# Block 1's transposes one tile later, and the rows of block 0 stored in halves

## The chip, the cores and the metric

The kernel runs on the 8 cores of one Trainium2 chip, the same program on each with its own share of the prompt. The metric is device time of the slowest core in microseconds. Engines are named TensorE (PE in the profile, its weight loads PEld), VectorE (DVE), ScalarE (ACT), GpSimd (POOL) and SyncE (SP), which here only issues transfers.

## The reference

One inference step of a decoder layer, d_model 1024, prompt of 2048 rows, 256 memory rows, 8 sample sequences of 4 rows. Its core, cut:

```python
h = rms_norm(x, pre_g);  z = h @ w_in
cb, cc, ch, cz, q, k, v, sz, mq, mz = split(z)
u = cc * ch
y_conv = cb * short_conv(u, conv_w) * silu(cz)            # 3 taps, 384 channels
y_swa  = swa_attention(q, k, v, sinks) * silu(sz)         # window 128, 6 heads, 2 kv heads, ALiBi, sink
y_mem  = mem_attention(mq, mk, mv) * silu(mz)             # 4 heads over 256 memory rows
y = concat(y_conv, y_swa, y_mem) @ w_out
out = x + rms_norm(y, post_g)
```

The same layer runs for the sample rows, whose keys and values come from caches. New convolution states, window keys and values, and memory keys and values are outputs too.

## The kernel before

Each core has 256 prompt rows (two blocks of 128, called block 0 and block 1), 128 rows ahead of them for the window, and 4 sample rows: 388 columns of h, features on the partitions. The input projection runs in tiles of 128 output features, `IN_TILES`, in the order V0 K0 Q0 Q1 Q2 Z0 Z1 Z2 M0 M1 Z3 Z4 CC0 CH0 CZ0 CB0 MK0 MK1 MV0 MV1 CC1 CH1 CZ1 CB1 CC2 CH2 CZ2 CB2 (numbers 0 to 27); then 8 output tiles follow. A tile is 24 matmuls: 8 slices of 128 features, each as three products of split numbers (`terms`, L526), since a float32 operand is split into a high part (ScalarE, `w_high`, L863) and a low part (VectorE for odd tiles, `w_low`, L1107, GpSimd for even ones, `split`, L437). Weights are loaded by SP well ahead; ScalarE converts a tile four places ahead (`HI_LEAD`), the low part is made three places ahead (`LO_LEAD`).

The rest is placed by tables of tile names (L108 to L112). Each engine walks the same list of tiles and does the small work that the tables hang on a tile, in the order of its own loop; every engine works strictly along its list and waits at semaphores. For the window attention of block i the tables say: scores behind tile `SWA_S[i]`, the transposes of the probabilities ("turn") behind `SWA_T[i]`, the product with the values behind `SWA_V[i]`.

- TensorE (L763 to L802): the tile, then mem_sums (behind CZ0), then scores, turn or values. `swa_turn` (L642) transposes 6 matrices `prob` in three pairs, each pair waiting for ScalarE's scaling (`sw_p`); `swa_values` (L649) waits for all three masked copies (`sw_pt`).
- VectorE (L1380 to L1441): evacuations of the tiles, `conv` (L1198) behind CH, `swa_pt` (L1245, the copies out of PSUM under the masks, L1250) at `SWA_T[i]`, `swa_y32_of` (L1254, the output rows `o_sum`) at `SWA_V[i]`.
- ScalarE (L1021 to L1085): `swa_y_hi` (L917) at `SWA_V[i]`. At CZ0 its list has `w_high` of tile 18, then the tanh of CZ0; at CB0 the scaled diagonal `m_diag` of the memory rows and conv_y's high part; `r_m` (L1058), which MV0 needs, follows at MK1.
- GpSimd (L486 to L508): `swa_y_lo` (L458) one tile after `SWA_V[i]`; at CB0 also `split(18)`, the power `rstd` of the memory rows (L498) and `conv_scale` (L466). VectorE's `conv_y` (L1210) waits for the latter, and the sample's `sample_max` follows it.

A projection tile writes one of three PSUM banks `pj` in turn and waits until the tile three places before is evacuated. At the end (`out_rows`, L1336) VectorE multiplies the output rows of each block by their gain, by `o_rstd` (a power on GpSimd), and adds the residual; SP stores them (L424 to L431). Block 0 is one instruction of 1024 columns and one store, block 1 two of 512 each. The sample rows come last.

Of the kernel before, what the change touches and what calls it, by code (L numbers as in the profile page):

```python
# [24 lines left out]
P = 128  # L25
D = 1024
# [4 lines left out]
NBLK = OWN // P  # L31
# [73 lines left out]
        EVAC[_name] = len(EVAC) + 1  # L105


SWA_S, SWA_T, SWA_V = ["Z0", "Z3"], ["M0", "CC0"], ["M1", "CH0"]  # L108
MEM_S, MEM_T, MEM_V = ["CC1", "CC2"], ["CZ1", "CZ2"], ["CB1", "CB2"]
M_AT = {"Z2": (0,), "M0": (1, 2), "M1": (3, 4), "Z3": (5,), "Z4": (6, 7)}  # L110
V_TURN, M_COLS, M_SPREAD, MK_SPLIT = "Q2", "CZ0", "MK0", "MV0"
# [3 lines left out]
LAST_COLS = [slice(0, D // 2), slice(D // 2, D)]  # L115
# [30 lines left out]
def layer(nc, xt_d, mt_d, x_rows, weights, bias_d, masks_d, post_g, small_d, cache_d,  # L146
          ck_old, cv_old,
          y_prompt, y_sample, conv_e, k_p, v_p, mk_p, mv_p, k_old, k_new, v_old, v_new):
    with ExitStack() as ctx:
# [3 lines left out]
        def sem(name):  # L153
            return ctx.enter_context(nc.semaphore(name))

        def sems(names):
            return [sem(n) for n in names.split()]
# [4 lines left out]
        def shared(end, at, buffers):  # L162

            out = []
            for name, shape, *dt in buffers:
                out.append(nc.alloc_sbuf_tensor_at(name, shape, *(dt or [F32]), offset=at))
                at += -(-int(np.prod(shape[1:])) * 4 // 32) * 32
            assert at <= end, (buffers, at, end)
            return out
# [25 lines left out]
        o_nat, o_nat_s, small = shared(nc.sbuf_base, m_at, [  # L195
            ("o_nat", [P, NBLK, D]), ("o_nat_s", [P, SG]), ("small", [P, 2 * SG + P])])
# [105 lines left out]
        out_done, s_tiles, o_squares, o_gained, o_means, o_rstds, y_rows = sems(  # L302
            "out_done s_tiles o_squares o_gained o_means o_rstds y_rows")
        s_sums, s_mean, s_rstd, s_rows = sems("s_sums s_mean s_rstd s_rows")
        stored = sem("stored")
# [16 lines left out]
        def wait_split(eng, n, half):  # L322

            pool, count = split_of(n, half)
            eng.wait_ge(pool_split if pool else vec_split, count)

        def ring_place(n):

            return n if n < EARLY[0] else n - len(EARLY)

        def raw_of(n):

            late = n - (N_TILES - LATE)
            if late >= 0:
                return late_raw[late], late_loaded[late], 16
            if n in EARLY:
                return early_raw[n - EARLY[0]], early_loaded[n - EARLY[0]], 16
            at = ring_place(n)
            return w_raw[at % RAW], w_loaded[at % RAW], (at // RAW + 1) * 16

        def wait_loaded(eng, n):
            _, loaded, count = raw_of(n)
            eng.wait_ge(loaded, count)
# [8 lines left out]
        def halves(n):  # L352
            return [slice(h * D // 2, (h + 1) * D // 2) for h in range(2)]
# [8 lines left out]
        @block.sync  # L362
        def _(sp):
            def load_w(n):
                raw, loaded, _ = raw_of(n)
                if n >= N_TILES - LATE:

                    sp.wait_ge(proj_done, N_IN)
                elif n > EARLY[-1]:
                    at = ring_place(n) - RAW  # L370
                    wait_split(sp, at if at < EARLY[0] else at + len(EARLY), 1)
                sp.dma_start(raw[:], weights[n]).then_inc(loaded, 16)

            def load_x(i):
                start, end = X_PIECES[i]
                part = slice(TAB + start * NT if start else 0, TAB + end * NT)
                sp.dma_start(x_g[:, part], xt_d[:, part]).then_inc(xt_loaded[i], 16)  # L377

            def load_half(n, half):
                part = halves(n)[half]  # L380
                signal = w_loaded[n] if half else half_loaded[n]
                sp.dma_start(w_raw[n][:, part], weights[n][:, part]).then_inc(signal, 16)


            load_half(0, 0)
            load_x(0)
            load_half(1, 0)
            load_x(1)
            load_x(2)
            load_half(0, 1)  # L390
            load_half(2, 0)
            load_half(1, 1)
            load_x(3)
            load_x(4)
            load_half(2, 1)
            load_w(3)
            sp.dma_start(masks[:], masks_d).then_inc(ident_loaded, 16)
            for n in range(4, 13):
                load_w(n)

            wait_split(sp, 6, 1)
            wait_split(sp, 7, 1)
            for h in range(2):
                sp.dma_start(m_t[:, h * KT // 2:(h + 1) * KT // 2, :], mt_d[h]).then_inc(mt_loaded[h], 16)
            for n in range(13, N_TILES - LATE):
                load_w(n)
            sp.dma_start(k_old, ck_old).then_inc(stored, 16)
            sp.dma_start(v_old, cv_old).then_inc(stored, 16)
            sp.wait_ge(evacuated, EVAC["K0"])
            sp.dma_start(k_p, k_sb[:, SAMPLE - W:SAMPLE]).then_inc(stored, 16)  # L410
            sp.dma_start(k_new, k_sb[:, SAMPLE:NT]).then_inc(stored, 16)
            sp.wait_ge(v_ready, 1)
            sp.dma_start(v_p, v_sb[:, NBLK, :, :]).then_inc(stored, 16)
            sp.dma_start(v_new, vn_s[:]).then_inc(stored, 16)
            sp.wait_ge(evacuated, EVAC["MK1"])
            sp.dma_start(mk_p, mk_sb[:, :, 0:NM // NCORES]).then_inc(stored, 16)
            sp.wait_ge(mv_ready, 2)
            sp.dma_start(mv_p, mv_sb[0:NM // NCORES, 0, :]).then_inc(stored, 16)
            for n in range(N_TILES - LATE, N_TILES):
                load_w(n)  # L420
            sp.wait_ge(ends_made, 1)
            sp.dma_start(conv_e, ends[:]).then_inc(stored, 16)

            sp.wait_ge(y_rows, 1)  # L424
            sp.dma_start(y_prompt[0:P, :], o_nat[:, 0, :]).then_inc(stored, 16)
            for i, cols in enumerate(LAST_COLS):
                sp.wait_ge(y_rows, NBLK + i)
                sp.dma_start(y_prompt[P:2 * P, cols], o_nat[:, 1, cols]).then_inc(stored, 16)
            sp.wait_ge(s_rows, 1)
            sp.dma_start(y_sample, o_nat_s[:]).then_inc(stored, 16)  # L430
            sp.wait_ge(stored, (11 + len(LAST_COLS)) * 16)  # L431

        @block.gpsimd
        def _(pool):
# [87 lines left out]
        def _(pe):  # L522
# [8 lines left out]
            def two_heads(products):  # L531


                passes = [((qh, kh), (qh, kl), (ql, kh)) for _, qh, ql, kh, kl in products]
                for i in range(3):
                    last = [mm(out, *passes[e][i], i == 0, i == 2) for e, (out, *_) in enumerate(products)]
                return last
# [563 lines left out]
        def _(dve):  # L1101
# [234 lines left out]
            def out_rows(b):  # L1336

                first = 2 * b
                for h in range(2):
                    cols = slice(h * FH, (h + 1) * FH)  # L1340

                    dve.wait_ge(o_squares, first + h + 1)
                    if h:
                        dve.scalar_tensor_tensor(out=o_mean[:, b:b + 1], in0=o_parts[:, b, 0:1], scalar=o_parts[:, b, 1:2],  # L1344
                                                 in1=eps[:], op0=ALU.add, op1=ALU.add).then_inc(o_means, 1)
                    dve.tensor_tensor(o_nat[:, b, cols], out_banks[b, h][:], g_post[:, cols], ALU.mult).then_inc(o_gained, 1)  # L1346
                dve.wait_ge(o_rstds, b + 1)
                dve.wait_ge(o_gained, 2 * b + 2)
                for cols in LAST_COLS if b else [slice(0, D)]:
                    dve.scalar_tensor_tensor(out=o_nat[:, b, cols], in0=o_nat[:, b, cols], scalar=o_rstd[:, b:b + 1],  # L1350
                                             in1=res[:, b, cols], op0=ALU.mult, op1=ALU.add).then_inc(y_rows, 1)

# [89 lines left out]
            for n in range(N_IN + LO_LEAD, N_TILES):  # L1442
                if n in VEC_TILES:
                    w_low(n)
            dve.wait_ge(post_loaded, 3 * 16)
            out_rows(0)
            out_rows(1)
            sample_rows()

# [132 lines left out]
```

## Time and profile before

| | |
|---|---|
| median of 3 runs | 159.48 us (151.65, 159.48, 165.35) |
| profiled execution | 151.0 us |
| its span on the slowest core (core 6) | 149.2 us |
| spans of the eight cores | 147.7 to 149.2 us |
| TensorE busy | 139.4 us, 93% |
| VectorE, ScalarE, GpSimd busy | 88.2, 92.4, 78.6 us |

The span runs from the first to the last instruction of a core; the profiled execution's own time lies 1.8 us above it. Times in the rows are counted from the span's start, per core. A row of a timeline merges instructions of one kind that follow each other; the bracket at its end says how long the engine stood idle before it and what released it. The chain of waits is followed back from the last instruction.

### The profile page before, as it was taken

Reading aid. Unit: us, or ns where it says so; the run is one execution under the profiler, and the core shown is the slowest. Engines: PE = TensorE matmul, PEld = TensorE weight load, DVE = VectorE, ACT = ScalarE, POOL = GpSimd, SP = SyncE. Lnnn points to the kernel's source line nnn. Section 1 sums busy time; section 2 is a strip of 40 time slices with the busy share of each in tenths; the row PEclk is TensorE's granted clock in tenths of the full one; section 3 lists DMA queues with packets and bytes.
Section 4 is the critical chain, followed back from the end, with each engine's and each line's share of the span. In section 5 each row is a group of like instructions: output and inputs, shape, how many; then the busy total and the mean of one; then the engine's idle time right before and its main releaser. Section 6 shows DMA issues by size and latency. Waiting matters only on the chain.

```text
span 149.2 us, 2888 instructions; the slowest of 8 cores (147.7 to 149.2 us)
## 1 busy us (share of the span) xinstructions
PE 139.4 (93%) x1058; PEld 126.1 (85%) x1058; DVE 88.2 (59%) x202; ACT 92.4 (62%) x212; POOL 78.6 (53%) x102
## 2 busy tenths in 40 slices
PE   7968799999999998799999999999999999999980
PEld 7857799999998997689999999998999786888740
DVE  0629964467959579697646814775187434300682
ACT  3349958998999999962449342863489267000530
POOL 2002518187469798184979937066823889700111
PEclk9999999999999999779999999999999999999997
DMA  4999999970999723746363519999900064000044
GB/s 116 210 311 265 314 345 350 334 282 16 299 359 353 239 85 92 244 165 209 125 206 96 192 31 299 174 294 303 343 8 0 0 261 162 4 0 0 0 161 155
DMA packets 9317, 27.62 MB, mean 185 GB/s; under 512 B 1556, under 2 KB 2360, under 8 KB 9304
## 3 DMA queue, kind: packets, MB, share of 16 engines
q1 hardware_dynamic: 8312, 23.25, 48.1%
q10 hardware_dynamic: 992, 4.20, 9.9%
q8 instruction: 8, 0.13, 0.4%
q14 instruction: 5, 0.04, 0.1%
HBM read 26.05 MB, written 1.51 MB: 185 GB/s over the span
## 4 chain that ended last, share of the span: by engine, by line
PE 77%; DMA 5%; DVE 5%; ACT 4%; issue 3%; POOL 2%; SPq 1%; POOLq 0%; ACTq 0%; DVEq 0%
PE pj L524 44%; PE pa L524 31%; DMA x_g<-in_xt 5%; DVE s_sb L1232 2%; POOL w_lo L444 1%; PE pa L681 1%; ACT w_hi L831 1%; DVE w_lo L1105 1%; DVE o_nat L1350 1%; ACT pa L844 1%; DVE o_nat L1346 1%; ACT h_hi L831 1%; PE pa L646 1%; ACT prob L831 1%; SPq L377 1%
## 5 line engine op out<-in xcount | busy, mean ns | idle before, releaser
L444 POOL TENSOR_TENSOR w_lo<-w_raw,w_hi 128x256 fp32r<-128x256 f32 x56 | 50.4, 930 | 34.1 <-ACT w_hi L831 34.1
L524 PE MATMUL pj<-h_hi,w_hi 128*128 128x260 f32 (+2 forms) x176 | 53.0, 301 | 3.0 <-DVE h_lo L1120 1.9
L524 PE MATMUL pj<-h_lo,w_hi 128*128 128x260 f32 (+2 forms) x176 | 51.5, 292 | 0.0
L524 PE MATMUL pj<-h_hi,w_lo 128*128 128x260 f32 (+2 forms) x176 | 51.3, 292 | 0.0
L524 PEld LDWEIGHTS pj<-h_hi,w_hi 128*128 128x128 f32 x176 | 33.8, 192 | 5.4 <-DVE h_lo L1120 2.2
L524 PEld LDWEIGHTS pj<-h_hi,w_lo 128*128 128x128 f32 x176 | 33.9, 193 | 0.0
L524 PEld LDWEIGHTS pj<-h_lo,w_hi 128*128 128x128 f32 x176 | 33.8, 192 | 0.0
L831 ACT ACTIVATE w_hi<-w_raw 128x1024 fp32r<-128x1024 f32 (+1 forms) x31 | 30.2, 981 | 0.8 <-DMA w_raw<-in_weights 0.8
L1105 DVE TENSOR_TENSOR w_lo<-w_raw,w_hi 128x1024 fp32r<-128x1024 f32 (+1 forms) x19 | 21.5, 1140 | 0.9 <-ACT w_hi L831 0.8
L524 PE MATMUL pa<-w_hi,y_hi 128*128 128x512 f32 x32 | 12.7, 397 | 0.0
L524 PE MATMUL pa<-w_lo,y_hi 128*128 128x512 f32 x32 | 12.5, 390 | 0.0
L524 PE MATMUL pa<-w_hi,y_lo 128*128 128x512 f32 x32 | 12.5, 389 | 0.0
L957 ACT ACTIVATE o_nat<-pa 128x512 f32<-128x512 f32 x4 | 2.4, 598 | 13.6 <-PE pa L524 13.6
L449 POOL TENSOR_TENSOR o_rstd<-o_mean,neg_half 128x1 f32<-128x1 f32 x3 | 1.6, 544 | 15.4 <-DVE o_mean L1344 13.0
L456 POOL TENSOR_TENSOR m_lo<-m_t,m_hi 128x256 fp32r<-128x256 f32 x8 | 6.0, 751 | 6.8 <-ACT m_t L831 6.8
L1346 DVE TENSOR_TENSOR o_nat<-pa,g_post 128x512 f32<-128x512 f32 x4 | 2.7, 687 | 10.6 <-ACT o_nat L957 10.6
L444 POOL TENSOR_TENSOR w_lo<-early_raw,w_hi 128x256 fp32r<-128x256 f32 x8 | 5.7, 738 | 4.7 <-ACT w_hi L831 4.7
L524 PE MATMUL pa<-ones 128*128 128x128 f32 x44 | 7.0, 319 | 1.1 <-DVE ones L1363 1.1
L831 ACT ACTIVATE h_hi<-x_g 128x388 fp32r<-128x388 f32 x8 | 4.6, 609 | 5.0 <-DMA x_g<-in_xt 5.0
L524 PEld LDWEIGHTS pa<-w_hi,y_hi 128*128 128x128 f32 x32 | 6.0, 188 | 2.0 <-issue 0.8
L524 PEld LDWEIGHTS pa<-ones 128*128 128x128 f32 x44 | 6.7, 233 | 1.1 <-DVE ones L1363 1.1
L524 PEld LDWEIGHTS pa<-w_hi,y_lo 128*128 128x128 f32 x32 | 6.0, 188 | 1.3
(205 smaller groups left out, 279.9 us busy)
## 6 DMA issues: line engine op xcount, KB each, us to landing
w_raw<-in_weights SPq DMA_DIRECT2D x26, 512.0 KB, 6.4
early_raw<-in_weights SPq DMA_DIRECT2D x4, 512.0 KB, 17.3
w_raw<-in_weights SPq DMA_DIRECT2D x6, 256.0 KB, 8.0
bias<-in_bias ACTq DMA_DIRECT2D x2, 768.0 KB, 9.3
late_raw<-in_weights SPq DMA_DIRECT2D x3, 512.0 KB, 5.7
x_g<-in_xt SPq DMA_DIRECT2D x3, 388.0 KB, 8.7
m_t<-in_mt SPq DMA_DIRECT2D x2, 512.0 KB, 6.8
res<-in_x_rows ACTq DMA_DIRECT2D x1, 1024.0 KB, 14.7
```

Of the source, the lines that this page charges most:

```text
L377: sp.dma_start(x_g[:, part], xt_d[:, part]).then_inc(xt_loaded[i], 16)
L444: last = pool.tensor_tensor(w_lo[slot][:, cols], raw[:, cols], w_hi[slot][:, cols].bitcast(F32), ALU.subtract)
L449: pool.tensor_tensor(out, of, neg_half[:, 0:n], ALU.pow).then_inc(signal, 1)
L456: return pool.tensor_tensor(out, whole, high.bitcast(F32), ALU.subtract)
L524: return pe.matmul(out, lhsT, rhs, start=start, stop=stop)
L646: last = pe.transpose(pa[a][:, e * P:(e + 1) * P], prob[:, 2 * a + e, 0:P], ident)
L681: last = pe.transpose(pa[3 + hh][:, (2 * kt + tb) * P:(2 * kt + tb + 1) * P], mprob[:, 2 * hh + tb, kt * P:(kt + 1) * P], ident)
L831: return act.activation(out, in_, ACT.Copy, scale=scale)
L957: act.activation(out, bank[:, 0:n], ACT.Square, scale=D ** -0.5, accum_out=part).then_inc(o_squares, 1)
L1105: return dve.tensor_tensor(out, whole, high.bitcast(F32), ALU.subtract)
L1232: last = dve.tensor_tensor_reduce(out=s_sb[:, h, 0:2 * W], in0=pa[a][:, e * 2 * W:(e + 1) * 2 * W], in1=bias[:, h, :], scale=-1.0, scalar= ...
L1346: dve.tensor_tensor(o_nat[:, b, cols], out_banks[b, h][:], g_post[:, cols], ALU.mult).then_inc(o_gained, 1)
```

## The change

Block 1's probabilities are turned behind CH0 instead of CC0, and multiplied with the values behind CZ0 instead of CH0. Because each engine hangs its part on the same names, the masked copies, the output rows and their high and low parts move too. The last multiplication of block 0's rows is cut in two halves of 512 columns, each stored when it is ready.

```diff
--- before.py
+++ after.py
@@ -105,7 +105,7 @@
         EVAC[_name] = len(EVAC) + 1
 
 
-SWA_S, SWA_T, SWA_V = ["Z0", "Z3"], ["M0", "CC0"], ["M1", "CH0"]
+SWA_S, SWA_T, SWA_V = ["Z0", "Z3"], ["M0", "CH0"], ["M1", "CZ0"]
 MEM_S, MEM_T, MEM_V = ["CC1", "CC2"], ["CZ1", "CZ2"], ["CB1", "CB2"]
 M_AT = {"Z2": (0,), "M0": (1, 2), "M1": (3, 4), "Z3": (5,), "Z4": (6, 7)}
 V_TURN, M_COLS, M_SPREAD, MK_SPLIT = "Q2", "CZ0", "MK0", "MV0"
@@ -421,14 +421,13 @@
             sp.wait_ge(ends_made, 1)
             sp.dma_start(conv_e, ends[:]).then_inc(stored, 16)
 
-            sp.wait_ge(y_rows, 1)
-            sp.dma_start(y_prompt[0:P, :], o_nat[:, 0, :]).then_inc(stored, 16)
-            for i, cols in enumerate(LAST_COLS):
-                sp.wait_ge(y_rows, NBLK + i)
-                sp.dma_start(y_prompt[P:2 * P, cols], o_nat[:, 1, cols]).then_inc(stored, 16)
+            for b in range(NBLK):
+                for i, cols in enumerate(LAST_COLS):
+                    sp.wait_ge(y_rows, 2 * b + i + 1)
+                    sp.dma_start(y_prompt[b * P:(b + 1) * P, cols], o_nat[:, b, cols]).then_inc(stored, 16)
             sp.wait_ge(s_rows, 1)
             sp.dma_start(y_sample, o_nat_s[:]).then_inc(stored, 16)
-            sp.wait_ge(stored, (11 + len(LAST_COLS)) * 16)
+            sp.wait_ge(stored, (10 + NBLK * len(LAST_COLS)) * 16)
 
         @block.gpsimd
         def _(pool):
@@ -1346,7 +1345,7 @@
                     dve.tensor_tensor(o_nat[:, b, cols], out_banks[b, h][:], g_post[:, cols], ALU.mult).then_inc(o_gained, 1)
                 dve.wait_ge(o_rstds, b + 1)
                 dve.wait_ge(o_gained, 2 * b + 2)
-                for cols in LAST_COLS if b else [slice(0, D)]:
+                for cols in LAST_COLS:
                     dve.scalar_tensor_tensor(out=o_nat[:, b, cols], in0=o_nat[:, b, cols], scalar=o_rstd[:, b:b + 1],
                                              in1=res[:, b, cols], op0=ALU.mult, op1=ALU.add).then_inc(y_rows, 1)
```

VectorE from CC0's evacuation on, before (pt are block 1's masked copies, u_buf and c_t CH0's evacuation and convolution, o_sum block 1's output rows):

```order
L1182 TENSOR_TENSOR cc_t<-pj,r_x 128x262
L1250 TENSOR_TENSOR pt<-pa,masks 128x2x256 x2
L1250 TENSOR_TENSOR pt<-pa,masks 128x2x2x128
L1105 TENSOR_TENSOR w_lo<-w_raw,w_hi 128x1024
L1137 TENSOR_TENSOR msq_sum<-msq_sum,pa 128x256 x2
L1187 TENSOR_TENSOR u_buf<-pj,cc_t 128x258
L1188 COPY u_buf<-x_g 128x2
L1189 TENSOR_TENSOR u_buf<-pj,cc_t 128x4
L1205 TENSOR_SCALAR c_t<-u_buf,x_g 128x262
L1208 SCALAR_TENSOR_TENSOR c_t<-u_buf,x_g,c_t 128x262 x2
L1262 SCALAR_TENSOR_TENSOR o_sum<-pa,gate 128x3x64 x2
L1154 TENSOR_TENSOR pj<-pj,r_x 128x260
```

and now:

```order
L1181 TENSOR_TENSOR cc_t<-pj,r_x 128x262
L1104 TENSOR_TENSOR w_lo<-w_raw,w_hi 128x1024
L1136 TENSOR_TENSOR msq_sum<-msq_sum,pa 128x256 x2
L1186 TENSOR_TENSOR u_buf<-pj,cc_t 128x258
L1187 COPY u_buf<-x_g 128x2
L1188 TENSOR_TENSOR u_buf<-pj,cc_t 128x4
L1204 TENSOR_SCALAR c_t<-u_buf,x_g 128x262
L1207 SCALAR_TENSOR_TENSOR c_t<-u_buf,x_g,c_t 128x262 x2
L1249 TENSOR_TENSOR pt<-pa,masks 128x2x256 x2
L1249 TENSOR_TENSOR pt<-pa,masks 128x2x2x128
L1153 TENSOR_TENSOR pj<-pj,r_x 128x260
L1261 SCALAR_TENSOR_TENSOR o_sum<-pa,gate 128x3x64 x2
```

The three copies pt moved from ahead of tile 15's split (w_lo) to behind the convolution, and CZ0's normalization (pj) stands ahead of o_sum.

GpSimd ahead of and behind the power rstd of the memory rows, before (the y_lo that reads o_sum is block 1's, g_t is conv_scale):

```order
L456 TENSOR_TENSOR m_lo<-m_t,m_hi 128x256 x3
L444 TENSOR_TENSOR w_lo<-w_raw,w_hi 128x256 x4
L456 TENSOR_TENSOR y_lo<-o_sum,y_hi 128x3x128
L444 TENSOR_TENSOR w_lo<-w_raw,w_hi 128x256 x4
L449 TENSOR_TENSOR rstd<-mean,neg_half 128x2
L469 TENSOR_TENSOR g_t<-g_t,r_x 128x260
L456 TENSOR_TENSOR y_lo<-cy_t,y_hi 128x256
L444 TENSOR_TENSOR w_lo<-w_raw,w_hi 128x256 x16
```

and now:

```order
L455 TENSOR_TENSOR m_lo<-m_t,m_hi 128x256 x3
L443 TENSOR_TENSOR w_lo<-w_raw,w_hi 128x256 x8
L448 TENSOR_TENSOR rstd<-mean,neg_half 128x2
L455 TENSOR_TENSOR y_lo<-o_sum,y_hi 128x3x128
L468 TENSOR_TENSOR g_t<-g_t,r_x 128x260
L455 TENSOR_TENSOR y_lo<-cy_t,y_hi 128x256
L443 TENSOR_TENSOR w_lo<-w_raw,w_hi 128x256 x16
```

The y_lo that stood between the splits of tiles 16 and 18 now stands between rstd and g_t.

## Rows read from the trace of the kernel before

**Rows 1.** Slowest two cores: us from first to last instruction, mean granted TensorE clock.

```profile
core 3: 148.8 us, clock 0.997
...
core 6: 149.2 us, clock 0.982
```

**Rows 2.** TensorE's timeline, core 6: start us, us, instruction, idle before and its releaser.

```profile
58.78 0.28 PE L524 MATMUL pj<-h_hi,w_lo 128*128 128x262 f32 x1
...
60.34 1.61 PE L646 MATMUL pa<-masks,prob 128*128 128x128 f32 x6 [1.28 <-ACT prob L831]
...
66.31 1.36 PE L524 MATMUL pa<-pt,v_sb 128*64 128x192 f32 x16
```

**Rows 3.** Busy time per engine (us, count), granted clock, DMA share and GB/s, core 6.

```profile
62.00:63.00 1.00, 1.00 (x7) 1.00 (x6) 1.00 (x3) 1.00 (x3) 0.09 (x1) 0.50 0.67 189
```

**Rows 4.** Chain that ended last, core 6: start us, us, what.

```profile
43.92 0.65 PE pa L646 x6
...
61.95 4.44 PE pj L524 x24
...
67.67 3.08 PE pj L524 x24
...
70.75 0.34 PE pa L524 x4
...
71.09 2.99 PE pj L524 x24
...
81.27 2.96 PE pa L524 x24
```

**Rows 5.** The same chain in core 0.

```profile
60.99 2.92 PE pj L524 x24
...
79.09 0.84 issue
...
79.93 3.11 PE pa L524 x24
```

**Rows 6.** VectorE's timeline, core 6, from the Z3 gate to block 1's output rows.

```profile
57.88 0.42 DVE L1177 SCALAR_TENSOR_TENSOR gate<-tanh_t,pj 128x260 f32<-128x260 f32 x1
...
61.76 0.42 DVE L1177 SCALAR_TENSOR_TENSOR gate<-tanh_t,pj 128x260 f32<-128x260 f32 x1 [1.12 <-ACT tanh_t L899]
...
62.44 1.88 DVE L1250 TENSOR_TENSOR pt<-pa,masks 128x512 f32<-128x512 f32 x3
...
64.23 1.60 DVE L1105 TENSOR_TENSOR w_lo<-w_raw,w_hi 128x1024 fp32r<-128x1024 f32 x1
...
66.61 0.42 DVE L1187 TENSOR_TENSOR u_buf<-pj,cc_t 128x258 f32<-128x258 f32 x1
...
69.28 0.62 DVE L1262 SCALAR_TENSOR_TENSOR o_sum<-pa,gate 128x192 f32<-128x192 f32 x2
```

**Rows 7.** VectorE's timeline, core 0: block 1's output rows.

```profile
68.34 0.61 DVE L1262 SCALAR_TENSOR_TENSOR o_sum<-pa,gate 128x192 f32<-128x192 f32 x2
```

**Rows 8.** VectorE's timeline, core 6: the mean of the memory rows and conv_y.

```profile
74.53 0.15 DVE L1334 TENSOR_SCALAR mean<-pa 128x2 f32<-128x2 f32 x1
...
76.70 0.16 DVE L1216 SCALAR_TENSOR_TENSOR y_s<-g_t,cb_t 128x4 f32<-128x4 f32 x1 [2.02 <-POOL g_t L469]
```

**Rows 9.** GpSimd's timeline, core 6: block 1's y_lo, rstd, conv_scale.

```profile
70.53 1.01 POOL L456 TENSOR_TENSOR y_lo<-o_sum,y_hi 128x384 fp32r<-128x384 f32 x1 [1.99 <-ACT y_hi L831]
...
75.25 0.71 POOL L449 TENSOR_TENSOR rstd<-mean,neg_half 128x2 f32<-128x2 f32 x1
...
75.92 0.74 POOL L469 TENSOR_TENSOR g_t<-g_t,r_x 128x260 f32<-128x260 f32 x1
```

**Rows 10.** VectorE's timeline at the end, core 6.

```profile
140.92 1.28 DVE L1350 SCALAR_TENSOR_TENSOR o_nat<-o_nat,o_rstd,res 128x1024 f32<-128x1024 f32 x1
...
143.64 1.41 DVE L1350 SCALAR_TENSOR_TENSOR o_nat<-o_nat,o_rstd,res 128x512 f32<-128x512 f32 x2
...
145.76 0.16 DVE L1356 TENSOR_SCALAR o_mean<-pj 128x1 f32<-128x1 f32 x1 [0.70 <-PE pj L524]
```

## The prediction

> **What bounds the kernel now.** I read the spans of the cores first: core 6 is the slowest with 149.2 us, core 3 next with 148.8 us [rows 1]. The profiled execution took 151.0 us, so 1.8 us lie around the span. I sum against that 151.0. The three runs shown (151.65, 159.48, 165.35) have a median 8 us higher, and no row explains that; the profiled execution stands nearest the lowest, and the forecast is for an execution like these two.
>
> Then TensorE's timeline around the moved step, for its one real stall. Behind CC0 (last matmul 58.78 + 0.28 = 59.06) TensorE waits for ScalarE's probabilities; the six transposes start at 60.34 and the next stage at 61.95 [rows 2, 4]. Where the probabilities were ready, six transposes took 0.65 us [rows 4]. The stall costs 61.95 - 59.06 - 0.65 = 2.24 us.
>
> Third, the granted clock: right behind that stall core 6 shows 0.50 (1.2 instead of 2.4 GHz) [rows 3], and CH0's 24 matmuls take 4.44 us [rows 4] against 2.92 us in core 0 [rows 5]: 1.52 us. Four cores (1, 5, 6, 7) pay this, four (0, 2, 3, 4) do not, after the same stall.
>
> Fourth, the chains behind it. In core 6 TensorE works without a gap from CB0 (71.09) on; MV0 starts at 81.27 and the rest is TensorE work to its last tile [rows 4]. In core 0 there is a gap of 0.84 us just before MV0, which starts at 79.93 [rows 5]; the other three cores that kept their clock show the same 0.84. So the cores that kept the clock gave part of it back: another chain limits MV0. It is VectorE's. In core 6 VectorE runs without a gap from the Z4 gate at 61.76 through block 1's masked copies (62.44), tile 15's split (64.23), the evacuation of CH0 (from 66.61) and the convolution to block 1's output rows o_sum at 69.28 [rows 6]. Measured from that o_sum, MV0 comes 81.27 - 69.28 = 11.99 us later in core 6 and 79.93 - 68.34 = 11.59 us in core 0 [rows 4, 5, 7].
>
> **The change part by part.** Nothing is computed that was not computed before, but for one VectorE row and one store.
>
> *The turn behind CH0.* TensorE goes from CC0 at 59.06 straight into CH0. The Z3 gate that frees its bank ends at 57.88 + 0.42 = 58.30 [rows 6], and its low weights stand ahead of that gate on VectorE's list. At 2.92 us [rows 5] CH0 ends at 61.98, after the probabilities (the old turn, which waited for them, was over at 61.95 [rows 4]), so six transposes take 0.65 and CZ0 runs 62.63 to 65.71 (3.08 [rows 4]). The Z4 gate that frees its bank ends at 62.18 [rows 6]. mem_sums adds 0.34 [rows 4]: TensorE stands at 66.05 before the values.
>
> *What the values wait for.* They need the three masked copies pt. On VectorE's list these now stand behind tile 15's split, the two square sums, CH0's evacuation and the convolution. None of that waits for anything new: CH0 is done at 61.98 and is evacuated only after the split. The list from 61.76 holds the same instructions as before in another order, so pt ends where o_sum used to begin, at 69.28. TensorE then stands from 66.05 to about 69.43 (0.15 for the end of the last copy and the signal, estimated from pt's 1.88 against the 1.79 to the next row [rows 6]): **a gap of 3.4 us with nothing in it, in place of 2.24 us of stall**. The values take 1.36 [rows 2, 4], and CB0 starts at 70.79, 0.30 earlier than 71.09 in core 6. In core 0 it would be 68.34 + 0.15 + 1.36 = 69.85, which is later than before. What TensorE saves before CZ0 it waits away behind it.
>
> *GpSimd.* Block 1's y_lo moves from before tile 18's split to between rstd and conv_scale. The split starts earlier, which buys nothing, because rstd waits for VectorE's mean. y_lo (1.01 [rows 9]) now delays conv_scale, for which VectorE's conv_y waits, and behind that sample_max, sample_exp and r_m, which MV0 needs. From CB0's end to MV0: mean at 74.53 against CB0's end 74.08 (71.09 + 2.99), 0.45, and 0.20 to rstd (0.15 for the mean and 0.05 to hand over); rstd 0.67 (75.25 to 75.92); y_lo 1.01; conv_scale 0.78 (75.92 to 76.70); conv_y to MV0 81.27 - 76.70 = 4.57 [rows 4, 8, 9]. Together 7.68 us. TensorE's own work over that stretch was 81.27 - 74.08 = 7.19, so this chain ends last.
>
> *ScalarE and SP.* ScalarE's wait before y_hi moves behind tile 18's conversion and CZ0's tanh; it holds up neither. The weight loads of SP keep their order and their releasing splits move by less than a tile's time. I cost both at nothing; their cover is the whole tile that each weight is loaded ahead.
>
> *The rows of block 0.* One VectorE row of 1.28 us becomes two that took 1.41 for block 1 [rows 10]: 0.13 us more. Behind block 1's rows VectorE stands 0.70 us waiting for TensorE's sample sum [rows 10], which hides it; without that cover it would cost 0.13. SP issues one store more, the first earlier; the end is set by the last small store, whose position is unchanged. I take 0, bounds -0.1 to +0.2.
>
> **The sum.** At full clock CB0 ends at 70.79 + 2.99 = 73.78 in core 6 and MV0 starts at 81.46, **0.19 us later** than before; in core 0 at 69.85 + 2.99 + 7.68 = 80.52, **0.59 us later**. The price of the new gap in clock is not shown by any row; its bounds are nothing (cores 0, 2, 3, 4 after the old stall) and 1.52 us per core (the others). I take 1.52 for the slowest core: the old stall was broken by three pairs of transposes and still lowered the clock in four of eight cores, the new one is longer and unbroken. The old clock loss in core 6 does not repay it, because VectorE's list hid all but 0.4 us (11.99 against 11.59). So core 6 loses 0.19 + 1.52 = 1.71 and reaches 150.9; core 3, taken like core 0, loses 0.59 + 1.52 = 2.11 and reaches 150.9. With the 1.8 around the span: **152.7 us**, 1.1% above 151.0.
>
> The Trainium skill ("TensorE: Matmul & The Clock Gate", What's actually happening) says that "the default state is throttled, and activity releases the throttle", so an engine that stands still is led back to the low clock. This speaks against the change: by that rule each core pays the 1.52, where by the rows alone half may. The slowest of eight cores comes out at 152.7 either way, unless all escape. The trace agrees as far as 0.50 behind the old stall shows it.
>
> **The rivals.**
> 1. *The gap without the clock.* TensorE waits the 3.4 us but no slow core falls to 1.2 GHz. For it: four cores kept the clock last time. Against: all that matter must. Cores 6 and 3 end at 149.4 both: 151.2 us. This is "not slower" for any measurement. Chance 0.17.
> 2. *The gap closes.* Faster: if the copies were done when mem_sums is (66.05), values would follow, CB0 would end at 66.05 + 1.36 + 2.99 = 70.40 and MV0 start at 78.08, 3.2 us earlier: 147.8 us. This decides at 66.05; VectorE would have to shed 3.2 us of a list of 7.5 us (61.76 to 69.28) that shows no idle time [rows 6]. Chance 0.05.
> 3. *A second loss.* The clock stays low into sample_scores and MK0, or y_lo and the splits of VectorE and GpSimd slow each other (tile 15's split took 1.60), and a further 1.5 us are lost before MV0: 154.2 us or more. Chance 0.13.
> 4. *Nothing changes,* since the table of places might not reach all engines. The order of the instructions shows the moves on TensorE, VectorE, ScalarE and GpSimd, so this is excluded.
>
> **How the numbers follow.** The forecast holds 0.65, the rivals 0.17, 0.05 and 0.13. A measurement of this kernel can tell about 2% from no change, 3.0 us. The forecast (+1.7) and the first rival (+0.2) lie within it, the second rival is just beyond on the fast side, the third on the slow side. With something for sizes I have wrong: faster 0.06, same 0.79, slower 0.15. The range goes from 150.4 (the first rival with VectorE's list 0.8 shorter) to 154.3 (the third rival), and leaves out the second.
>
> **What the profile will show.** Right: no wait for prob at the turn; TensorE idle about 3.4 us before the values, released by VectorE's pt; a granted clock near 0.5 in CB0 on most cores; MV0 1.7 to 2.1 us later; y_lo between rstd and g_t on GpSimd; the tail as before. The forecast is wrong if VectorE's pt ends well before 69.28, if the clock stays at 1.00 behind the gap in cores 3 and 6, or if TensorE has slack behind MV0 that takes the delay in.

## The result, and the profile after

The changed kernel took 155.19 us (median of six runs) beside 152.05 us of the kernel before: ratio **1.0194 [1.0122, 1.0267]**. (Ratios, here and below, leave out executions in which the cores of a die were disturbed; without them the two medians here are 154.95 and 151.91 us.) The forecast was 152.7 us in a range of 150.4 to 154.3, or 1.011 against its own base of 151.0: the direction was right, and the loss too small. The profiled execution took 155.44 us. Its spans, where [rows 1] had 148.8 and 149.2:

```profile
core 0: 150.9 us, clock 0.970
...
core 3: 152.6 us, clock 0.973
core 4: 153.6 us, clock 0.978
...
core 6: 151.1 us, clock 0.970
```

All eight cores now show a clock of 0.970 to 0.989; before, four stood at 0.992 to 0.999. Core 0, which had kept its clock before, shows why. Its chain of waits (start us, us, what), to be held against [rows 4, 5]:

```profile
66.56 1.89 DVE pt L1249 x3
68.45 0.04 issue
68.49 2.39 PE pa L523 x16
70.89 4.36 PE pj L523 x24
75.24 0.83 PE pa L523 x7
...
79.57 2.87 PE pj L523 x24
82.44 0.34 issue
82.78 1.30 PE pa L523 x9
```

The masked copies pt end at 68.45, the values start at 68.49 and take 2.39 us where they took 1.36 [rows 2], and CB0 takes 4.36 where it took 2.99 [rows 4]; MV0 starts at 82.78, where it was 79.93 [rows 5]. TensorE's timeline of that core has the transposes without any wait, and the wait where the forecast put it:

```profile
60.87 0.81 PE L645 MATMUL pa<-masks,prob 128*128 128x128 f32 x6
...
64.40 0.50 PE L523 MATMUL pa<-ones,msq_sum 128*128 128x1 f32 x4
68.49 2.39 PE L523 MATMUL pa<-pt,v_sb 128*64 128x192 f32 x16 [3.59 <-DVE pt L1249]
```

And the stretches of that core (columns as in [rows 3], the clock stands before the DMA share): CZ0's end and the gap, the values, CB0 in two parts, what follows.

```profile
64.00:68.40 4.40, 0.90 (x9) 0.82 (x7) 4.29 (x9) 1.82 (x2) 4.40 (x6) 0.83 0.45 156
68.50:70.80 2.30, 2.30 (x16) 1.06 (x16) 0.28 (x1) 0.39 (x1) 1.46 (x3) 0.50 0.51 199
70.90:73.00 2.10, 2.10 (x10) 2.10 (x11) 2.05 (x4) 1.39 (x2) 0.00 (x0) 0.50 0.00 0
73.00:75.20 2.20, 2.20 (x17) 2.06 (x16) 0.04 (x1) 0.08 (x1) 0.00 (x0) 0.84 0.58 182
75.30:82.00 6.70, 6.70 (x56) 6.23 (x56) 3.55 (x11) 3.73 (x10) 4.81 (x5) 1.00 0.25 92
```

In core 0 the clock falls inside the gap (0.83 over it), is at 0.50 through the whole of the values and most of CB0, and is back at 1.00 from the sample's scores on. It did not fall at that point everywhere: in core 5 the values still ran at full speed, and the whole price lies in CB0 (its chain):

```profile
69.49 1.36 PE pa L523 x16
70.85 4.61 PE pj L523 x24
```

Core 3, the slowest of those that started on time, is worse off (its chain):

```profile
69.65 2.40 PE pa L523 x16
72.05 4.92 PE pj L523 x24
...
84.50 3.11 PE pa L523 x24
```

VectorE's list in core 6, to be held against [rows 6]: the same instructions, no stall between them, and pt at the place that o_sum had.

```profile
61.77 1.22 DVE L1104 TENSOR_TENSOR w_lo<-w_raw,w_hi 128x1024 fp32r<-128x1024 f32 x1
62.90 0.94 DVE L1136 TENSOR_TENSOR msq_sum<-msq_sum,pa 128x256 f32<-128x256 f32 x2
...
66.85 1.87 DVE L1249 TENSOR_TENSOR pt<-pa,masks 128x512 f32<-128x512 f32 x3
68.65 0.42 DVE L1153 TENSOR_TENSOR pj<-pj,r_x 128x260 f32<-128x260 f32 x1
71.24 0.62 DVE L1261 SCALAR_TENSOR_TENSOR o_sum<-pa,gate 128x192 f32<-128x192 f32 x2 [2.17 <-PE pa L523]
```

MV0 starts 1.8 to 3.5 us later than before on the eight cores, counted from block 0's transposes; the forecast had 1.7 to 2.1. Behind MV0 nothing changed: from its start to the end of the span it is 68.1 to 68.3 us in the eight cores, 68.1 to 68.2 before.

### The profile page after: what moved, and what is told of

The parts are those of the page before. It is cut to its first block, busy times and chain, and to the rows that moved or that the text cites. A ratio compares the mean times of both kernels' runs of the same rounds, so it can differ in the third digit from the quotient of the medians.

```text
span 153.6 us, 2890 instructions; the slowest of 8 cores (150.6 to 153.6 us)
## 1 busy us (share of the span) xinstructions
PE 140.6 (92%) x1058; PEld 127.1 (83%) x1058; DVE 87.6 (57%) x203; ACT 92.6 (60%) x212; POOL 76.5 (50%) x102
## 4 chain that ended last, share of the span: by engine, by line
PE 65%; DVE 9%; issue 4%; ACT 3%; POOLq 0%; POOL 0%; ACTq 0%; DVEq 0%
PE pj L523 33%; PE pa L523 29%; DVE w_lo L1104 2%; DVE s_sb L1231 1%; DVE pt L1249 1%; PE pa L680 1%; DVE o_nat L1349 1%; DVE o_nat L1345 1%; ACT diag L830 1%; DVE c_t L1207 1%; DVE c_t L1204 1%; DVE msq_sum L1136 0%; ACT o_nat L956 0%; PE pa L645 0%; ACT prob L830 0%
## 5 line engine op out<-in xcount | busy, mean ns | idle before, releaser
L443 POOL TENSOR_TENSOR w_lo<-w_raw,w_hi 128x256 fp32r<-128x256 f32 x56 | 47.7, 882 | 34.4 <-ACT w_hi L830 34.4
L523 PEld LDWEIGHTS pj<-h_hi,w_lo 128*128 128x128 f32 x176 | 33.4, 190 | 0.0
L1104 DVE TENSOR_TENSOR w_lo<-w_raw,w_hi 128x1024 fp32r<-128x1024 f32 (+1 forms) x19 | 20.3, 1077 | 1.4 <-ACT w_hi L830 1.4
L455 POOL TENSOR_TENSOR m_lo<-m_t,m_hi 128x256 fp32r<-128x256 f32 x8 | 6.5, 823 | 6.4 <-ACT m_t L830 6.4
```

The costliest lines, as they stand in the source:

```text
L443: last = pool.tensor_tensor(w_lo[slot][:, cols], raw[:, cols], w_hi[slot][:, cols].bitcast(F32), ALU.subtract)
L455: return pool.tensor_tensor(out, whole, high.bitcast(F32), ALU.subtract)
L523: return pe.matmul(out, lhsT, rhs, start=start, stop=stop)
L1104: return dve.tensor_tensor(out, whole, high.bitcast(F32), ALU.subtract)
```

## The experiments

One distance serves all of them: from the start of block 0's transposes to the start of MV0, per core, by TensorE's timeline. It is 37.14 to 37.47 us before (mean 37.28) and 39.12 to 40.65 after (mean 39.71). The line numbers of kernels made from the changed one are one lower than before's (in e4 and e7, behind the line that they add, they are before's again).

### The two halves of the change apart

The changed kernel with the old table, so that only block 0's rows differ; and the kernel before with the new table.

```diff
 # e1_stores_only, from the changed kernel
-SWA_S, SWA_T, SWA_V = ["Z0", "Z3"], ["M0", "CH0"], ["M1", "CZ0"]
+SWA_S, SWA_T, SWA_V = ["Z0", "Z3"], ["M0", "CC0"], ["M1", "CH0"]
 # e2_tables_only, from the kernel before
-SWA_S, SWA_T, SWA_V = ["Z0", "Z3"], ["M0", "CC0"], ["M1", "CH0"]
+SWA_S, SWA_T, SWA_V = ["Z0", "Z3"], ["M0", "CH0"], ["M1", "CZ0"]
```

> The kernel before with only the rows of block 0 cut in two instructions and two stores; the tables of places as before. Theory (all of the loss lies in the moved transposes and values): ratio to before 1.00, within 0.3%; TensorE's stall behind CC0 and MV0's start as before; one more VectorE row of about 0.13 us ahead of a 0.6 us wait. Rival (the stores cost something): ratio 1.005 to 1.02, the end of the span later against TensorE's last tile.

> The kernel before with only the tables changed: transposes behind CH0, values behind CZ0, one store for block 0. Theory: the whole loss is here, ratio 1.015 to 1.025; TensorE idle 3.6 us before the values, CB0 4.3 us or more on most cores, MV0 2 to 3 us later counted from block 0's transposes. Rival (the stores are part of it): ratio 1.005 to 1.012.

The stores alone: ratio 0.9964 [0.9908, 1.002], MV0 at 37.11 to 37.49. The table alone: 153.88 us, 1.0128 [1.0042, 1.0215], MV0 at 39.17 to 40.61 and an idle of 3.57 to 3.70 us ahead of the values. This ratio lies between the two expectations, below the theory's 1.015 and just above the rival's 1.012, and CB0 took 4.3 us or more on two cores only. On the cores the loss is nevertheless that of the changed kernel (MV0 at 39.5 in the mean, 39.7 there), and e1 shows none: the loss is the table's.

### Is it the clock or the place?

First the gap of the changed kernel was filled with matmuls that nothing reads: 28, and later 14, behind the memory sums.

```diff
                 if name == M_COLS:
                     mem_sums()
+                    keep_warm(28)      # e4_gap_warm;  14 in e7_gap_warm14
```

> The changed kernel with 28 matmuls of ones on ones (unused results, about 3.1 us) on TensorE behind mem_sums, inside the wait for the masked copies; nothing else moved. Theory (of the loss, 2 to 3 us are the clock that falls in the gap, and the wait itself costs about 0.2 to 0.6): values 1.3 us, CB0 3.0 to 3.1 us, granted clock 1.00; MV0 12.0 to 12.2 us behind the end of the copies instead of 14.3; ratio 1.000 to 1.006. Rival (the wait itself costs, the clock little): ratio 1.015 to 1.02.

> The changed kernel, with 14 matmuls that nothing reads behind the memory sums (28 of them took 6.4 us, so 14 take about 3.2 us, inside the gap of 3.6). Theory (the clock price is what stands above the forecast's full-clock sum): the clock is 0.97 or more from CZ0 to CB0 on all cores, values 1.3 us, CB0 3.08, MV0 12.0 us behind the start of the values on every core, MV0 37.5 to 37.9 us behind block 0's transposes against 37.28 in the kernel before and 39.71 in the changed one; ratio to the kernel before 1.000 to 1.007. Rival (the clock is not it: the added matmuls or a late chain cost the same): MV0 at 39 or more, ratio 1.014 to 1.022.

e4 missed its ratio: 1.0165 [1.009, 1.0241]. The 28 matmuls took 6.50 us instead of the 3.1 expected, more than the gap holds, and the values waited for them rather than for VectorE. For the clock it answers all the same; TensorE's timeline of core 0 (each of these matmuls leaves two records):

```profile
64.89 6.50 PE L523 MATMUL pa<-ones 128*128 128x128 f32 x56
71.32 1.36 PE L523 MATMUL pa<-pt,v_sb 128*64 128x192 f32 x16
```

The values are back at 1.36 us, CB0 is 3.08 or 3.09 on all cores, and from the values' start to MV0 it is 11.97 to 11.99 us on all eight, against 13.40 to 14.85 in the changed kernel. So the clock cost **1.43 to 2.88 us per core** there, 2.0 in the mean. With 14 matmuls, which fit, the chain of core 2 reads:

```profile
67.00 1.89 DVE pt L1250 x3
68.89 0.04 issue
68.93 1.36 PE pa L523 x16
70.29 3.07 PE pj L523 x24
...
80.56 0.33 issue
80.89 3.11 PE pa L523 x24
```

MV0 comes 37.67 to 37.76 us behind the transposes, ratio 1.0024 [0.9982, 1.0066]. So the later place of the values by itself costs 0.4 us in the mean (37.71 against 37.28), which the times don't tell from nothing; the other 2.0 us that the changed kernel loses are the clock.

### The changed kernel again

> The changed kernel once more, unaltered, to stand beside the others of this set. Theory (a loss of about 2.5 us on every core): ratio 1.013 to 1.021, MV0 39.1 to 40.7 us behind block 0's transposes, values 2.0 to 2.4 us and CB0 3.4 to 5.0 us. Rival (part of the loss was one core's late start in one execution): ratio 1.005 to 1.012.

An exact copy: 153.88 us beside 151.86, ratio 1.0127 [1.0051, 1.0202], at the lower end of the theory's range (1.013 to 1.021); MV0 at 39.14 to 40.60. The loss on the cores is the same as in the first result (means 39.61 and 39.71); the 155.19 us of that result hold something more, which is taken up below.

### The gap closed: the copies where they were

The changed kernel, but VectorE makes block 1's copies behind CC0, as the kernel before did; TensorE keeps its new places. That is the second rival's case ("the gap closes").

```diff
-                    if name == SWA_T[i]:
+                    if name == ("M0", "CC0")[i]:
                         swa_pt(i)
```

> The changed kernel with one thing put back: on VectorE the three masked copies of block 1 stand where they stood before, right behind CC0's evacuation and ahead of tile 15's split. Theory (VectorE's list makes TensorE wait): TensorE idle under 0.3 us before the values, granted clock 1.00 through CB0, CB0 starts about 3.5 us earlier than before; MV0 then about 2 us earlier than before, limited by VectorE's and GpSimd's chain behind CB0; ratio 0.98 to 0.99. Rival (GpSimd's y_lo ahead of conv_scale is what costs): MV0 no earlier than before, ratio 1.00 to 1.01. Rival (values behind CZ0 are too late in any case): ratio as of the changed kernel, 1.02.

Faster than the kernel before, but by less than expected: 150.91 us, 0.9917 [0.9872, 0.9962], just outside the theory's 0.98 to 0.99. VectorE is late for something else now. TensorE's timeline of core 0, and its chain:

```profile
66.35 0.58 PE L523 MATMUL pa<-ones,msq_sum 128*128 128x1 f32 x4 [1.31 <-DVE msq_sum L1136]
```

```profile
66.35 1.86 PE pa L523 x20
68.22 4.61 PE pj L523 x24
```

The memory sums wait 1.31 us here, 1.29 to 1.43 in the eight cores, for the square sums that VectorE makes behind tile 15's split. Behind that wait the clock fell on four of the eight cores (CB0 3.83 to 4.61 us there, 3.07 to 3.08 on the others), and these four had not all waited longer than the rest. On those four MV0 stands at 37.05 to 37.20, on the others at 36.04 to 36.12 with 0.87 us of idle ahead of it.

So the memory sums were moved behind the values as well:

```diff
                 if name == M_COLS:
-                    mem_sums()      # stood ahead of swa_values(i), now behind it
```

> The changed kernel with two places altered: VectorE's masked copies of block 1 stand behind CC0 again (as in the kernel e3_copies_first), and TensorE's memory sums stand behind block 1's values instead of ahead of them. Theory (what loses time is TensorE's wait in this stretch, which also lowers the clock; in e3 it was the 1.31 us before the memory sums): with the sums behind the values nothing on TensorE waits more than 0.3 us between CZ0 and CB0, the granted clock is 0.97 or more there on all cores and CB0 takes 3.06 us on all eight (e3: 3.8 to 4.6 on four). MV0 is then limited on every core by VectorE's mean behind tile 17's split, 36.0 to 36.2 us behind block 0's transposes, and TensorE idles about 0.9 us before MV0. Ratio to the kernel before 0.980 to 0.992. Rival (the clock falls in this stretch on some cores whether TensorE waits or not): CB0 over 3.8 us on about four cores again, MV0 at 37.1 on these, ratio 0.990 to 0.996 as e3.

MV0 came to 36.09 to 36.12 on all eight cores, as expected, and the wait ahead of the sums was gone. The ratio was outside what either theory gave: 0.9979 [0.9931, 1.0027]. The time saved collects ahead of MV0, and the clock falls there. The chain of core 0:

```profile
77.23 1.78 issue
79.01 4.39 PE pa L523 x24
```

MV0 takes 4.39 us instead of 3.11 in core 0, and core 1 does the same (from MV0 to the end 69.5 and 69.6 us, elsewhere 68.1). Two slow cores of eight are enough, since the slowest is the time. (CB0's step of 3.46 us in this kernel is no clock: the sample's scores wait 0.34 us for o_sum.)

### What holds MV0

On top of e5, GpSimd's y_lo of block 1 stands behind conv_scale, and VectorE's low half of weight 17 behind the mean (the places where they stood are left out below).

```diff
 # GpSimd
+                if name[:2] == "CB":
+                    conv_scale(int(name[2]))
                 for i in range(NBLK):
                     if name == after(SWA_V[i]):
                         swa_y_lo(i)
 # VectorE, behind the mean
                     m_stats()
+                    w_low(17)
```

> As e5_sums_behind_values, and the chain from VectorE's mean to MV0 is shortened in two places: GpSimd's low half of block 1's values is made behind conv_scale rather than ahead of it, and VectorE's low half of weight 17 is made behind the mean rather than ahead of it. Theory (with the gap gone, VectorE's late mean and GpSimd's y_lo are what holds MV0): the split takes 1.5 us off the mean and y_lo 1.0 us off conv_scale, until TensorE's own work is the bound: MV0 33.7 to 34.8 us behind block 0's transposes, ratio 0.968 to 0.982. Rival (weight 17 then comes late for its tile, or another operand of sample_exp is as late): MV0 at 35 to 36, or a wait of TensorE at the tile that uses weight 17, ratio 0.98 to 0.992.

0.9908 [0.9861, 0.9954], MV0 at 35.57 to 35.64: 0.5 us earlier than in e5 where 1.3 to 2.4 were expected, so the rival. Three lines say why. GpSimd, then ScalarE, both in core 2:

```profile
70.70 1.70 POOL L448 TENSOR_TENSOR rstd<-mean,neg_half 128x2 f32<-128x2 f32 x1
```

```profile
76.96 1.04 ACT L830 ACTIVATE w_hi<-w_raw 128x1024 fp32r<-128x1024 f32 x1
77.91 0.36 ACT L830 ACTIVATE r_m<-pa 128x256 f32<-128x256 f32 x1
```

The power rstd takes 1.70 us instead of 0.71, since VectorE's split of weight 17 (70.38 to 71.82) now runs beside it. And TensorE's MV0 starts at 78.36, when r_m is made: r_m stands on ScalarE's list behind sample_exp and a weight split of 1.04 us, though TensorE's part of it was ready at 74.15. What the slower power delays reaches MV0 through this place of r_m alone: in e9, below, it still takes 1.69 us and TensorE no longer waits. So r_m was made one tile earlier:

```diff
-                if name == after(M_SPREAD):    # stood behind w_high and sample_exp
+                if name == M_SPREAD:           # now ahead of both
                     act.wait_ge(m_spread, 1)
                     copy(r_m[:], pa[4][:, NM:2 * NM]).then_inc(m_kept, 1)
```

> As e6_chain_short, and ScalarE copies r_m (which TensorE's MV0 waits for) one tile earlier: ahead of the weight split and of sample_exp, not behind both. Theory (in e6 the 1.35 us that TensorE idles before MV0 are ScalarE's place for r_m, behind sample_exp and a weight split of 1.04 us, and no longer the chain from the mean): no idle over 0.1 us before MV0, MV0 34.2 to 34.4 us behind block 0's transposes (e6: 35.6), clock 0.99 or more, span behind MV0 as before (68.0 to 68.3), ratio 0.979 to 0.985. Rival (the rest cannot start earlier: the weights of the tiles behind, or the sample's transposes behind MV0, come no sooner): MV0 at 34.3 but the span behind it 69 or more, ratio 0.988 to 0.994.

> The kernel of e9_rm_early once more, unaltered, for a tighter interval. Theory (a gain of 3.1 us on every core): ratio 0.975 to 0.984, MV0 34.0 to 34.3 us behind block 0's transposes on all cores, clock 0.99 or more. Rival (the gain was in part the few runs of the kernel before that it stood beside): ratio 0.985 to 0.992.

0.9764 [0.9657, 0.987] and, again, 0.9739 [0.9637, 0.9841]; 149.08 and 149.50 us. MV0 at 34.09 to 34.17 on all sixteen cores of the two profiles, 3.2 us earlier than before. Both ratios lie just under the ranges expected, and both intervals rest on few runs of the kernel before (two and three); what the cores show, 3.2 of 151.9 us or 0.979, lies inside both. TensorE in core 2 of e9 has no idle left around MV0, which starts at 77.77 (stretches, columns as above):

```profile
71.00:74.00 3.00, 3.00 (x28) 2.59 (x27) 1.72 (x4) 1.71 (x4) 3.00 (x4) 1.00 0.16 66
74.00:77.00 3.00, 3.00 (x26) 2.95 (x25) 2.85 (x8) 1.65 (x5) 1.74 (x3) 1.00 0.68 212
77.00:80.00 3.00, 3.00 (x27) 3.00 (x27) 2.93 (x8) 3.00 (x9) 2.91 (x4) 1.00 0.62 182
```

**This kernel beats both.** It keeps the moved transposes and values, and of the gaps only the 0.34 us are left that the sample's scores wait for o_sum, as in e5.

Last, the two edits at r_m apart, each put on the changed kernel alone (the diffs are those above), to test the forecast's y_lo step:

> The changed kernel, with GpSimd's low half of block 1's values behind conv_scale instead of ahead of it. Theory (the forecast's chain: y_lo's 1.01 us on GpSimd ends last before MV0): conv_y comes 1.0 us earlier, the 0.34 us that TensorE idles before MV0 go on every core, and no more than that. Rival (the wait before MV0 is set by ScalarE's list, not by y_lo): the 0.34 stay. Ratio 1.010 to 1.018 either way.

> The changed kernel, with ScalarE's copy of r_m one tile earlier, as in e9_rm_early, and nothing else altered. Theory (y_lo's chain ends at r_m only because r_m stands behind sample_exp and a weight split): the 0.34 us before MV0 go on every core with y_lo left where it is. Rival (y_lo's chain reaches MV0 another way): the 0.34 stay. Ratio 1.010 to 1.018 either way.

From CB0's end to MV0 it is 7.60 us in core 0 of the changed kernel, 7.44 with y_lo behind and 7.11 with r_m early; the idle ahead of MV0 is 0.34 to 0.35, 0.16 to 0.18, and none. Neither theory holds whole for y_lo: taking 1.0 us from ahead of conv_scale gave 0.17. VectorE's timeline of e10 shows where the rest went, and GpSimd's what ran beside it:

```profile
77.47 0.96 DVE L1215 SCALAR_TENSOR_TENSOR y_s<-g_t,cb_t 128x4 f32<-128x4 f32 x1 [1.54 <-POOL g_t L468]
```

```profile
77.39 1.02 POOL L455 TENSOR_TENSOR y_lo<-o_sum,y_hi 128x384 fp32r<-128x384 f32 x1
```

y_s, four columns, took 0.96 us where the changed kernel has 0.16: it ends at 78.43, when y_lo does (78.41). The step went from GpSimd's list into VectorE's. The ratio of e11 is 1.0142 [1.0016, 1.0267]; e10 had too few runs for one.

## Why the prediction missed, step by step

- **The stall at the turn goes; TensorE runs into CH0 without a gap.** Right (no wait at 60.87).
- **pt ends where o_sum began.** Right. Core 0 was to start its values at 68.49 and did; core 6 was to start them at 69.43 and, counted from its own transposes, was 0.1 later. The gap is 3.57 to 3.70 us, forecast 3.4. Part of the fit is luck: in core 6 tile 15's split took 0.40 us less than before, and the convolution behind it 0.40 more.
- **From the values to MV0 12.03 us at full clock (1.36 + 2.99 + 7.68).** Right: 11.97 in e4, and with e7's filled gap MV0 comes 0.53 to 0.63 us later than before on the four cores that had kept their clock (forecast 0.59) and 0.25 to 0.34 on the other four (forecast 0.19). The 0.19 is 0.15 too small by a slip of reading: the chain dates MV0 in core 6 by the end of the matmul ahead of it, 81.27 [rows 4], while TensorE's timeline before has its first matmul at 81.12:

```profile
81.12 0.36 PE L524 MATMUL pa<-w_hi,m_hi 128*128 128x256 f32 x1
```

Within these 12 us, TensorE's own work behind CB0 is 7.11 (forecast 7.19) and the chain through mean, rstd, y_lo and conv_scale ended 0.50 later (forecast 0.49). The chain's last link was seen only as "conv_y to MV0 4.57": e11 shows that ScalarE's order at r_m is what turns that lateness into a wait, and e10 that y_lo's full 1.01 is not to be had back.
- **The stores, ScalarE and SP at nothing.** Right (e1; the tail). Block 0's rows take the 0.13 us more, and the wait of 0.70 [rows 10] behind block 1's is shorter by 0.12. VectorE at the end, core 6:

```profile
142.85 1.41 DVE L1349 SCALAR_TENSOR_TENSOR o_nat<-o_nat,o_rstd,res 128x512 f32<-128x512 f32 x2
...
147.69 0.16 DVE L1355 TENSOR_SCALAR o_mean<-pj 128x1 f32<-128x1 f32 x1 [0.58 <-PE pj L523]
```

- **The price of the clock, "I take 1.52 for the slowest core": this step failed, in size.** The 1.52 was read from one stage behind the old stall [rows 4, 5], and then served as the upper bound too. But here the values stand right behind the gap, ahead of CB0, and on seven of the eight cores they lost clock as well: 2.39 against 1.36 [rows 2] in core 0 is 1.03 us that the sum did not have; CB0 added 1.28 there, and up to 1.84 in core 3. The measured price (the time from the values to MV0 above e4's 11.97) falls into two groups: 1.43 to 1.53 us on cores 1, 2, 4 and 5, which is the size forecast, and 2.31 to 2.88 on cores 0, 3, 6 and 7. The forecast was for the slowest core, and so for the upper group. In e8 three cores (1, 6, 7) and in e2 two (5, 6) paid 2.3 to 2.9, the others 1.4 to 1.5. What decides which core pays the larger price stays open. The upper bound had to be every stage behind the gap at half speed until a row shows the clock back, not the one stage of a shorter stall.
- **The rule that the prediction quotes from the Trainium skill ("TensorE: Matmul & The Clock Gate", What's actually happening).** By that rule each core pays, where the rows left room for half: behind the gap of 3.6 us all eight paid, in the result and in e2 and e8.
- **"The forecast is for an execution like these two."** Also wrong, by about 1 us: executions of the kernel before had medians of 152.05, 152.07 and 151.86 us beside the result and the two large sets, not 151.0. The profiled one was a quick one, and the sum was put on its slowest core. One more core came late in the profile after: core 4's transposes of block 0 start at 46.45, those of the others at 42.80 to 43.85. Far ahead of the change, ScalarE waits there for a weight:

```profile
24.91 1.06 ACT L830 ACTIVATE w_hi<-w_raw 128x1024 fp32r<-128x1024 f32 x1 [3.23 <-DMA w_raw<-in_weights]
```

Core 4 sets the 155.44 us; without it core 3's 152.6 would, 1.0 us less. Core 3 was forecast at 150.9: of the 1.7 us it is above that, 1.30 are the clock (14.85 us from the values to MV0 instead of 12.03 + 1.52), 0.29 a later start (its first transposes at 43.85 against 43.56 before) and 0.1 the copies. The profile of e8 has no core that late (its transposes start at 42.15 to 43.96). Such starts may be why the same kernel gave 155.19 in the first result and 153.88 in e8, but of the executions without a profile only the spans are known, so this is not shown. The forecast's 1.011 lies inside the intervals of e2 and e8 and just below that of the first result; how much of the 1.0194 is chance can't be parted further with these runs.

- **The rivals.** The third ("a second loss", 154.2 or more) is nearest in time but not in place: the clock did not stay low into the sample's scores (0.83 us on every core). The first (the gap without the clock, 0.2 us more than before) is what e7 built: 1.0024. The second (the gap closes, MV0 3.2 us earlier, 147.8) was built by e3, e5, e6 and e9: merely putting the copies back gave 0.9917, as each time the next late operand opened another gap; only with all of these edits does MV0 come 3.2 us earlier, and the time is 149.1 to 149.5. Which of them e9 could do without was not tried.

## What to carry to other kernels

A gap on TensorE has two prices, its length and the clock behind it; bound the second by every stage that follows the gap at half speed, starting with the first one, and not by one stage behind an earlier, shorter stall. Moving TensorE's part and VectorE's part of a step by one shared table loses what TensorE gains if VectorE's list is the later of the two: move one side alone, then follow the wait to the next late operand until none is left. And a forecast for the slowest of eight cores needs the usual slowest core, not that of the one execution that happens to be profiled.

## What the runs showed of the hardware

- The length of a wait did not say by itself whether the clock falls. Behind 1.3 us it fell on four of eight cores (before, and e3), behind 1.35 us ahead of MV0 on none (e6), behind 1.78 us on two (e5), behind 3.6 us on all eight, each time in the profile of one execution (for 3.6 us also in those of e2 and e8). In the changed kernel it stayed low or fell after the gap, though TensorE worked without a pause: the values took 1.97 to 2.40 us on seven cores instead of 1.36, and CB0 0.4 to 1.8 us more than 3.08 on all eight. Core 5 still showed 1.00 from 69.5 to 70.7, right behind the gap, and 0.50 from 70.8 to 73.9.
- 14 matmuls that nothing reads, in a gap of 3.6 us, kept the mean clock of all eight cores at 0.99 to 1.00 and the values at 1.36 us (e7).
- VectorE and GpSimd held each other up: y_s 0.96 us instead of 0.16 (e10), rstd 1.70 instead of 0.71 (e6). The Trainium skill ("SBUF — State Buffer", Who interferes with whom) says that a VectorE instruction with both inputs in SBUF and a GpSimd instruction that reads SBUF use one port in common, and that the one that comes second is blocked until the first is through. The rows agree: y_lo started 0.08 us ahead of y_s and both ended at 78.4, and rstd, begun at 70.70, ended 0.58 us behind the weight split that had started at 70.38.
